# Half-width products in the levels of a triangular inversion, in an eight-core block kernel

## The diff under test

In a level only every second block of columns is new. Both products now take as moving operand only these columns (the even blocks of T for X, the odd blocks of TT for Z), 32 instead of 64, with the same weights of 64x64, and write them packed into half of the bank. The copy to X and the masked merge handle these 32 columns of each tile through strided views. Level 0 and the transposes stay.

```diff
+        def half_blocks(ap, l, odd):
+            return ap.rearrange("p (n two b) -> p n two b", two=2, b=1 << l)[:, :, odd, :]
+        def half_blocks_of(ap, l, odd):
+            return ap.rearrange("p i (n two b) -> p i n two b", two=2, b=1 << l)[:, :, :, odd, :]
...
+            def level_heads(dst, left, right, l, odd):
+                for q in halves:
+                    last = mm(dst[q, :].rearrange("p (n b) -> p n b", b=1 << l), left[q, :], half_blocks(right[q, :], l, odd),
+                              start=True, stop=True)
+                return last
...
+            at32 = lambda b, i: b[:, i * CH // 2:(i + 1) * CH // 2]
...
-                    last = heads(at64(b, i), MT[:, 8 * g + i, :], T[:, 8 * g + i, :])
+                    last = level_heads(at32(b, i), MT[:, 8 * g + i, :], T[:, 8 * g + i, :], l, 0)
...
-                    last = heads(at64(b, i), X[:, g % 2, i, :], TT[:, 8 * g + i, :])
+                    last = level_heads(at32(b, i), X[:, g % 2, i, :], TT[:, 8 * g + i, :], l, 1)
...
-                    copy(X[:, g % 2, :, :], split(b[:, :], 8)).then_inc(s["x_out"], 1)
+                    copy(half_blocks_of(X[:, g % 2, :, :], l, 0),
+                         b[:, 0:8 * CH // 2].rearrange("p (i n b) -> p i n b", i=8, b=1 << l)).then_inc(s["x_out"], 1)
...
-                b = split(done(name)[:, :], 8)
+                b = done(name)
                 if l == 0:
-                    v_.tensor_tensor(MT[:, at, :], b, over(up, 8), MUL)
-                merged = v_.copy_predicated(TT[:, at, :], over(lvl[:, l, :], 8), b)
+                    v_.tensor_tensor(MT[:, at, :], split(b[:, :], 8), over(up, 8), MUL)
+                    merged = v_.copy_predicated(TT[:, at, :], over(lvl[:, l, :], 8), split(b[:, :], 8))
+                else:
+                    merged = v_.copy_predicated(half_blocks_of(TT[:, at, :], l, 1), half_blocks_of(over(lvl[:, l, :], 8), l, 1),
+                                                b[:, 0:8 * CH // 2].rearrange("p (i n b) -> p i n b", i=8, b=1 << l))
```

## The program it belongs to

```python
def step(state, inp):
    r_t, w_t, k_t, v_t, a_t, b_t = inp
    sa = jnp.einsum('bhij,bhj->bhi', state, a_t)
    state = state * w_t[:, :, None, :] + sa[..., None] * b_t[:, :, None, :] + v_t[..., None] * k_t[:, :, None, :]
    y = jnp.einsum('bhij,bhj->bhi', state, r_t)
    return state, y
```

## Baseline

| | us |
|---|---|
| time, median of 3 runs (859.64 to 861.61) | 860.86 |
| the profiled execution: its own time | 859.09 |
| its span on the slowest core | 857.0 |
| TensorE matmul busy (PE) | 749.2 (87%) |
| TensorE weight load busy (PEld) | 462.6 (54%) |
| VectorE (DVE) / ScalarE (ACT) busy | 256.9 / 166.6 |
| DMA: bytes moved, mean rate | 250.07 MB, 292 GB/s |

### Its profile

One profiled execution on the slowest core, in us unless ns is written; L12 is line 12 of the kernel. 1 busy time (PEld: TensorE's weight loads), 2 busy tenths in 40 slices (PEclk: granted clock), 3 DMA queues, 4 the chain that ended last, 5 costly groups with the idle time before them and its releaser, 6 DMA issues.

```text
span 857.0 us, 15126 instructions; the slowest of 8 cores (847.5 to 857.0 us)
## 1 busy us (share of the span) xinstructions
PE 749.2 (87%) x6814; PEld 462.6 (54%) x6814; DVE 256.9 (30%) x365; ACT 166.6 (19%) x271; POOL 47.9 (6%) x46
## 2 busy tenths in 40 slices
PE   4799999999999989999999999999976666666576
PEld 3698979869986655565456569444421222222121
DVE  1876777967233332013430142200000000000000
ACT  2456463021321212112300111310100000000000
POOL 1244512000000000000000000000000000000000
PEclk9999999989999999999888888988999999999999
DMA  8954435896566976999999999899999999999996
GB/s 209 334 189 165 161 111 191 255 325 249 169 221 241 315 288 241 310 341 344 337 341 337 346 340 334 280 350 345 349 326 344 347 350 321 344 344 349 332 344 253
DMA packets 35504, 250.07 MB, mean 292 GB/s; under 512 B 4016, under 2 KB 4144, under 8 KB 5872
## 3 DMA queue, kind: packets, MB, share of 16 engines
q1 hardware_dynamic: 34848, 246.14, 84.1%
q0 software_dynamic: 448, 2.88, 1.3%
q10 hardware_dynamic: 144, 0.08, 0.1%
HBM read 248.83 MB, written 0.26 MB: 291 GB/s over the span
## 4 chain that ended last, share of the span: by engine, by line
PE 63%; DMA 29%; DVE 4%; ACT 1%; SPq 1%; issue 1%; POOL 0%; DVEq 0%; ACTq 0%
PE st L459 26%; DMA ring<-in_panels 14%; PE mb L488 7%; PE st L431 7%; PE st L566 4%; DMA ring<-in_out_panels 4%; DMA vT<-in_panels 4%; PE st L801 4%; DMA vT<-in_out_panels 4%; DMA MTT<-in_panels 4%; PE st L528 2%; PE st L530 2%; PE st L529 2%; PE st L442 2%; PE mb L642 1%
## 5 line engine op out<-in xcount | busy, mean ns | idle before, releaser
L459 PE MATMUL st<-ring,vecs 128*64 128x512 f32 x320 | 81.1, 634 | 23.4 <-DMA ring<-in_panels 22.9
L528 PE MATMUL st<-xhi,whi 128*128 128x256 f32 x256 | 74.8, 292 | 6.0 <-DVE wlo L1202 3.8
L529 PE MATMUL st<-xlo,whi 128*128 128x256 f32 x256 | 73.1, 285 | 0.0
L530 PE MATMUL st<-xhi,wlo 128*128 128x256 f32 x256 | 73.0, 285 | 0.0
L1516 DVE TENSOR_TENSOR chain<-st,vecs 128x256 f32<-128x256 f32 x11 | 4.7, 425 | 224.9 <-ACT vecs L1147 224.9
L459 PE MATMUL st<-ring,hn 128*64 128x512 f32 x272 | 69.4, 623 | 1.1 <-DVE MTT L1323 1.1
L459 PEld LDWEIGHTS st<-ring,vecs 128*64 128x64 f32 x320 | 23.4, 143 | 68.9 <-issue 39.8
L528 PEld LDWEIGHTS st<-xhi,whi 128*128 128x128 f32 x256 | 49.7, 194 | 7.8 <-DVE wlo L1202 4.3
L872 ACT ACTIVATE by_tokens<-st,rs 128x512 f32<-128x512 f32 x23 | 15.8, 687 | 192.1 <-PE st L459 192.1
L442 PEld LDWEIGHTS st<-cst,by_tokens 128*64 128x64 f32 x816 | 34.8, 142 | 29.8 <-issue 25.8
L872 ACT ACTIVATE by_tokens<-st 128x512 f32<-128x512 f32 x28 | 16.7, 596 | 174.6 <-PE st L459 174.4
(11 more groups left out here) (329 smaller groups left out, 996.3 us busy)
## 6 DMA issues: line engine op xcount, KB each, us to landing
ring<-in_panels SPq DMA_DIRECT2D x130, 1024.0 KB, 14.2
vecs<-in_panels SPq DMA_DIRECT2D x26, 1024.0 KB, 24.1
MTT<-in_panels SPq DMA_DIRECT2D x15, 1024.0 KB, 28.9
kT<-in_panels SPq DMA_DIRECT2D x11, 1024.0 KB, 20.3
vT<-in_panels SPq DMA_DIRECT2D x11, 1024.0 KB, 21.6
hn<-in_panels SPq DMA_DIRECT2D x10, 1024.0 KB, 33.6
ring<-in_out_panels SPq DMA_DIRECT2D x8, 1024.0 KB, 33.6
gates<-in_panels SPq DMA_DIRECT2D x6, 1024.0 KB, 31.6
```

Source lines behind the costliest of these rows:

```text
L459: last = mm(b[halves[k % 2], :], tokens(k), w[:, k % KW * NC:(k % KW + 1) * NC], start=k < 2, stop=k >= kd - 2)
L528: mm(dst, w_hi, xhi[:, k, :], start=k == 0, stop=False)
L529: mm(dst, w_hi, xlo[:, k, :], start=False, stop=False)
L530: last = mm(dst, w_lo, xhi[:, k, :], start=False, stop=k == KD - 1)
```

## Measured

Change in run time: +1.0%.

The changed kernel takes 869.65 us (median of 11 runs) against 860.98 us for the kernel before (11 runs): ratio 1.0105, 95% interval 1.0078 to 1.0131, so it is about 1% slower. The profiled execution took 871.57 us, with a span of 869.5 us on its slowest core, core 2.

A forecast was written before the change was run, and what follows sets the result against it. The prediction took TensorE to bound the five levels, with the weight DMA setting the pace behind them. It put 1.5 us on faster products and, with part of the waits, about 1.6 us in all: 859.2 us, range 853.0 to 861.8.

The forecast's parts named there:

- Pace of a product: Five levels, 64x64 products: weight loads set the pace; from 29 to between 25 and 29 ns an instruction, estimated 1.5 us.
- Size of the gain: Whole kernel: 1.5 us from 1280 instructions, plus perhaps part of the 2.6 us of waits; together about 1.6 us.
- TensorE is the bound: Through the five levels TensorE is busy almost without a break, so time saved there should mostly reach the end.
- The sum: Five levels: 1280 instructions times 1 to 2 ns, plus perhaps part of the waits, about 1.6 us saved.
- The 2.6 us of waits: Waits put down to TensorE in the five levels; shorter copies and merges would remove perhaps part of them.
- The way to the other side: Levels 1 and 2: gapped two-element blocks slow reads, copies and merges, stalling on X or T; some 2 us, ending at 863.

## Looking back

### Why the prediction was wrong

The measured outcome is a loss of 1.05%, and its main cause is TensorE's clock. With products of 32 columns around it, a pause of TensorE in level 4 lets the granted clock fall from 1.00 to 0.50 (2.4 to 1.2 GHz) on six of eight cores, for 23.9 or 27.3 us. The level stage then takes 100.5 us in the mean of those six cores, against 89.9 in the mean of the eight cores before: 10.6 us lost on each. The weight DMA idles with it (share 0.43 and 0.38 of its engines in two stretches of the fall, 0.77 and 0.74 before), and as it is the limit behind the levels, nothing is made up for: the spans of these six cores rose from 852.7 to 863.5 us in the mean.

- **Pace of a product: right that the columns don't set it.** The prediction said that a 64x64 product is paced by its weight loads and that half the columns would buy next to nothing. Half the columns did: a product with its changeover went from 1.08 to 1.05 us, the second of two in a row stayed at 0.93 to 0.94. That it is the load that paces it, and not another fixed cost of an instruction, is argued; no run changed the weights. The Trainium skill, page TensorE: Matmul & The Clock Gate, section LDWEIGHTS, gives a load time that depends only on the weight columns (107 ns for 128 of them, by its formula). The trace comes near: about 114 to 117 ns for an instruction with 128x128 weights, whether 65 or 128 columns moved.
- **Size of the gain: not shown.** 1.6 us was forecast. The rows give an estimate of about 1 us: 40 products at 0.01 to 0.03 us each, and the wait for the last merge, which fell from 1.13 to 0.85 us. The one core whose clock held throughout took 87.8 us for the level stage, where the eight cores before took 88.9 to 91.3; with two fill steps moved and no fall, the narrow kernel and the wide one took 89.29 and 89.75 us in the mean of eight cores that differ among themselves by up to 4 us. As a whole the gain is not beyond this scatter.
- **The step that failed: "TensorE is the bound", with its clock taken as given.** The sum held loads, columns and waits, all at the granted clock of 1.00 of the stretch before, and no term for what thinner work does to that clock. That term measured 10.6 us, over six times the forecast gain. The 2.6 us of waits were read as something that shorter copies might remove. But they name no releaser, so no copy or merge was behind them, and with shorter copies and merges the pauses stayed; one of them, in level 4, is the other half of the cause. It was in the kernel before too, up to 1.69 us long, and harmless there.
- **The way to the other side named the wrong thing.** It was that reads and copies in two-element blocks would stall levels 1 and 2. The slower element is real for the merge: in level 1, with blocks of two, 256 elements took 0.73 us, as long as 512 before, against 0.40 to 0.44 us from level 2 on. No stall came of it. With the strided copies and merges kept and the products at 64 columns, the kernel took 854.65 us against 855.46 before on the same chip, ratio 0.9995, with no fall. With narrow products and the old copies and merges it took 864.21 us there, ratio 1.0073.
- **Level 4 is the place.** With only level 4 narrow the kernel took 867.02 us, ratio 1.0075, with three cores at 0.50. With level 4 wide and the other four narrow it took 856.87 us, ratio 1.0021 with 1 inside the interval, and no long fall. (Both on that same other chip.)
- **It takes both, as far as the runs go.** In the three profiled kernels whose level 4 was narrow and whose fill steps lay as before, 13 cores paused for 1.28 us or more in level 3 or in the first product of level 4; 11 fell for over 20 us, one for 3.4 us, one not there. The 11 other cores, with 0.89 us or less in that product or no pause, did not fall at that place. With level 4 wide, 12 cores in three kernels paused in that product for 1.27 to 1.80 us and none fell. The two together are no full rule. A pause of 1.87 us in a wide level 2 brought a dip of 3.5 us, and one of 1.27 us in a narrow level 2 a dip of 3.4 us. Pauses of 1.25, 1.38 and 1.68 us in a narrow product of level 1, with products of 64 columns behind it, brought none. With all levels narrow and two 512-column fill steps moved to the start of level 4, no pause exceeded 1.16 us and none fell. The Trainium skill, page TensorE: Matmul & The Clock Gate, section What's actually happening, says that the clock gate lets through half or all of the pulses depending on how busy the array has lately been. The trace agrees on the two levels, 1.00 and 0.50, and has a third one beside them, 0.81, on two cores each in two of the kernels with narrow products. The engine's busy time was 10.00 of 10 us at 1.00 and at 0.50, so that share does not tell the two levels apart.

What stays open is where the pause comes from. It names no releaser, and comes while the DMA engines are nearly full (share 0.98 in the two microseconds of it on core 2). It is bound to the count of TensorE's instructions. In all eight profiled kernels every pause over 0.1 us between 255 and 345 us that names no releaser follows the 2249th, 2375th, 2753rd, 3005th, 3131st, 3257th or 3383rd matmul of the program, places that lie 126 matmuls or a multiple apart, with their weight loads about 256 instructions; the one in level 4 is the 3131st. The page of the profile also lists a DMA queue of its own for instructions (54 packets, 0.88 MB). That fits the loading of instructions behind the weight traffic, but this was not tried. Nor was the pause changed without moving columns as well.

### What to carry to other kernels

Where rows show that small matmuls are paced by their weight loads, fewer moving columns save almost nothing, and in this kernel they came with a fall of the clock. Before thinning TensorE's work, look for pauses of a microsecond or more in that stretch, and price a fall to half clock beside the gain. Read the granted clock of every core and not only of the mean, since the slowest core sets the time, and put wide work next to such a pause.

### What the runs showed of the hardware

- The falls have few sizes here. Worked out from stretches of 5 us, the time at 0.50 was 23.8 to 23.9 or 27.3 us in each of the 11 long falls of three kernels, and 3.4 to 3.5 us in the short dips from full clock. The long ones went on though TensorE was busy for 10.00 of 10 us.
- A pause of 1.28 us was enough on one core with 32 columns in level 4; one of 1.80 us was not on two cores with 64.
- A busy share tells nothing of the clock: PE was busy for 10.00 of 10 us at either clock, with 114 instructions or with 168.
- Half the elements don't halve the time: a copy went from 597 to 384 ns, and a merge from 0.73 to 0.44 us where the blocks of columns have four elements or more. With blocks of two it stayed at 0.73 us.
